# Retention in an fp32 two-block transformer kernel: the weighted values as three products of upper and lower parts

## The edit

The weighted values become products of parts.

- The values are held as an upper part (`rvh`, where `rv` was) and a lower part. The lower parts of heads 0 and 1 lie in `xn`, those of heads 2 and 3 in the part of `arena` that the rotation uses (`rtm`), both idle by then; for the latter VectorE waits for `rot_out`.
- ScalarE still copies each value bank, now to the upper part, and signals `hi_out` instead of freeing the bank. VectorE subtracts the upper part from the bank (`values_low`) and frees the bank with that instruction. The call for slot pair 8 stands in the loop over `c`, behind `ahead` of slot 0.
- TensorE makes the scores ahead of slot pair 14, no longer behind it. The banks of the scores, and those of slot pair 14, change with that: the scores have banks 4 to 7, pair 14 has banks 0 and 1.
- The decayed scores are split also: ScalarE writes four upper parts of 128x384, VectorE four lower parts.
- For each head `weighted` (three plain fp32 matmuls) becomes three calls of `product`, which is nine matmuls of 128x128 by 128x512.
- The table of decays is loaded ahead of slots 14 and 15.

```diff
@@ plan, retention
-        for c in (10, 12, 14):
+        for tt in range(TT):
+            his.take(k + "v", (8, tt))
+        for c in (10, 12):
             slot(k + "w", [c, c + 1])
             bank(k + "w", [(c, tt) for tt in range(TT)])
+            for tt in range(TT):
+                his.take(k + "v", (c, tt))
         tabs.take(k + "decay", 0, weight=16)
-        bank(k + "s", range(4))
+        bank(k + "s", range(4), True)
+        slot(k + "w", [14, 15])
+        bank(k + "w", [(14, tt) for tt in range(TT)])
+        for tt in range(TT):
+            his.take(k + "v", (14, tt))
@@ buffers
-        rv = area(6144, TT, 2048)
+        rvh = parted(6144, TT, 2048)
+        rvl = parted(4096, 4, 512)
         rg = area(10240, TT, 2048)
         rsd = area(14336, RH, MAP)
+        rpd = [parted(15872, RH, MAP), parted(14336, RH, MAP)]
+        def value_low(h, tt):
+            return xnr[:, tt, h * RDV:(h + 1) * RDV] if h < 2 else rvl[:, 2 * (h - 2) + tt, :]
@@ TensorE, retention
-                for c in (10, 12, 14):
+                def values(c):
                     token_pair([slots[k + "w", c + i] for i in range(2)], [banks[k + "w", (c, tt)] for tt in range(TT)])
+                values(10)
+                values(12)
                 wait(V["rot_out"], (8, 19)[n])
...
-                for c in range(8, 16, 2):
-                    for tt in range(TT):
-                        evacuated(pe, banks[k + "w", (c, tt)])
+                values(14)
...
                 for h in range(RH):
-                    in_sbuf(k + "s", [h])
+                    wait(V["scores_split"], 4 * n + h + 1)
+                    for tt in range(TT):
+                        evacuated(pe, banks[k + "w", (8 + 2 * h, tt)])
                     for tt in range(TT):
                         o, end = open_bank(banks[k + "o", 2 * h + tt])
-                        weighted(o[:, :], rsd[:, h, :], lambda kt: rv[:, kt, h * RDV:(h + 1) * RDV], tt, end)
+                        for kt in range(tt + 1):
+                            b = (0, P, 2 * P)[tt + kt]
+                            product(o[:, :], lambda i: rpd[i][:, h, b:b + P], lambda i: values_of(h, kt)[i],
+                                    kt == 0, kt == tt, end if kt == tt else None)
@@ ScalarE, retention
                 def values(c):
                     for tt in range(TT):
-                        copies(k + "w", (c, tt), rv[:, tt:tt + 1, (c - 8) * 256:(c - 6) * 256])
+                        u = banks[k + "w", (c, tt)]
+                        full(act, u)
+                        A(rvh[:, tt, (c - 8) * 256:(c - 6) * 256], bank[u.r][:, :], ACT.Copy).then_inc(V["hi_out"], 1)
...
                 for c in (10, 12, 14):
-                    for i in range(2):
-                        weights.ahead(slots[k + "w", c + i])
+                    weights.ahead(slots[k + "w", c])
+                    if c == 14:
+                        for h in range(RH):
+                            evacuated(act, banks[k + "s", h])
+                            A(rpd[0][:, h, :], rsd[:, h, :], ACT.Copy).then_inc(V["hi_out"], 1)
+                    weights.ahead(slots[k + "w", c + 1])
@@ VectorE, retention
+                def values_low(c):
+                    for tt in range(TT):
+                        u = banks[k + "w", (c, tt)]
+                        dve.wait_ge(V["hi_out"], his[k + "v", (c, tt)].uses + 1)
+                        TTO(value_low(c // 2 - 4, tt), bank[u.r][:, :], f32(rvh[:, tt, (c - 8) * 256:(c - 6) * 256]),
+                            ALU.subtract).then_inc(bank_read[u.r], 1)
                 for c in range(8):
                     weights.ahead(slots[k + "w", c])
+                    if c == 0:
+                        values_low(8)
                     rotated(c, 8 * n + c, cosr, sinr, n0, n0 + c)
-                for c in range(10, 16):
+                for c in range(10, 15):
                     weights.ahead(slots[k + "w", c])
...
+                    if c == 12:
+                        values_low(10)
+                        dve.wait_ge(V["rot_out"], (8, 19)[n])
+                    if c == 14:
+                        values_low(12)
...
+                for h in range(RH):
+                    dve.wait_ge(V["hi_out"], his[k + "s", h].uses + 1)
+                    TTO(rpd[1][:, h, :], rsd[:, h, :], f32(rpd[0][:, h, :]), ALU.subtract).then_inc(V["scores_split"], 1)
+                weights.ahead(slots[k + "w", 15])
+                values_low(14)
```

More of the change, by code:

```diff
@@ L370, in build @@
         x = sb("x", TT, D)
+        xn_at = -(-nc.sbuf_base // 32) * 32
         xn = sb("xn", TT, D)
+        xnr = nc.alloc_sbuf_tensor_at("xn_parts", [P, TT, D], F32R, offset=xn_at)
         spl = [sb(f"split{i}", 2 * DT * S, dt=F32R) for i in range(2)]
@@ L381, in build @@
         prows = trig[:, 2:4, :].rearrange("p a s -> p (a s)").rearrange("p (l a n) -> p l a n", l=DEPTH, a=2)
+        arena_at = -(-nc.sbuf_base // 32) * 32
         arena = sb("arena", 17408)
+        arenar = nc.alloc_sbuf_tensor_at("arena_parts", [P, 17408], F32R, offset=arena_at)
         bank = [ctx.enter_context(nc.psum_tensor(f"bank{r}", [P, 512], F32)) for r in range(NSUM)]
@@ L394, in area, with parted @@
             return a
+        def parted(at, *shape):
+            return arenar[:, at:at + int(np.prod(shape))].rearrange("p (a b) -> p a b", b=shape[1])
         ident = con[:, C_ID:C_ID + P]
@@ L472, in build, with values_of @@
         yT2 = parts(1, 0, 1, 2048, DT, S)
+        def value_low(h, tt):
+            return xnr[:, tt, h * RDV:(h + 1) * RDV] if h < 2 else rvl[:, 2 * (h - 2) + tt, :]
+        def values_of(h, tt):
+            return rvh[:, tt, h * RDV:(h + 1) * RDV], value_low(h, tt)
         def lru_part(i, g):
@@ L491, in build @@
                  "conv_scaled conv_done silu_done hid_ready hid_used relu_done rot_out gn_var gn_std ro_gated "
-                 "ry_ready lru_nl lru_gelu lru_exp lru_ratio lru_root lru_product lru_y mcT_ready ckv_squared ckv_var ckv_std cn_ready "
+                 "ry_ready scores_split lru_nl lru_gelu lru_exp lru_ratio lru_root lru_product lru_y mcT_ready ckv_squared ckv_var ckv_std cn_ready "
                  "mla_max mla_probs tab_full tab_free hi_out product_ready ln_mean ln_std ln_scaled trig_ready out_ready stored").split()
@@ L678, in retention @@
                 sp.dma_start(tab[:, 0:RH * MAP], I["decay"]).then_inc(V["tab_full"], 16)
-                for c in range(16, 24, 2):
+                for c in range(14, 24, 2):
                     values(c)
```

## The program it belongs to

```
q, k, v, g = split(x @ w_in)                       # 4 heads, dk 256, dv 512
q = rope(q);  k = rope(k) * dk ** -0.5
s     = einsum('bhid,bhjd->bhij', qi, ki) * intra_decay     # chunks of 128 tokens
inner = einsum('bhij,bhjv->bhiv', s, vi)
cross = einsum('bhid,bhdv->bhiv', qi * q_decay, state)
out   = inner + cross
y     = normalise(out per head) * gn_g * silu(g)
return y @ w_o
```

## Where the time went without the edit

| | us |
|---|---|
| median of 3 runs | 2062.28 |
| lowest and highest run | 2061.63, 2063.21 |
| the profiled execution, its own time | 2061.49 |
| its span | 2059.7 |
| TensorE busy | 2045.9 |
| VectorE busy | 1543.2 |
| ScalarE busy | 1054.0 |
| GpSimd busy | 171.0 |

### One profiled run, no edit

One profiled execution on the slowest core, in us unless ns is written; L12 is line 12 of the kernel. 1 busy time (PEld: TensorE's weight loads), 2 busy tenths in 40 slices (PEclk: granted clock), 3 DMA queues, 4 the chain that ended last, 5 costly groups with the idle time before them and its releaser, 6 DMA issues.

```text
span 2059.7 us, 26975 instructions
## 1 busy us (share of the span) xinstructions
PE 2045.9 (99%) x11155; PEld 1756.6 (85%) x11155; DVE 1543.2 (75%) x1705; ACT 1054.0 (51%) x1237; POOL 171.0 (8%) x94
## 2 busy tenths in 40 slices
PE   9999999999999999999999999999999999999998
PEld 7988888898988888778888988888888888788887
DVE  6988899789979767676766797666876667567665
ACT  5574655456556555455443665445644345455432
POOL 3001121020112105000000000000000006000000
PEclk9999999999999999999999999999999999999999
DMA  8544555564455556555655665655366656455653
GB/s 269 174 144 164 187 192 192 181 195 144 144 190 198 185 179 193 176 184 178 211 186 183 189 204 183 206 190 156 130 204 207 198 183 205 143 188 180 214 194 102
DMA packets 244597, 377.15 MB, mean 183 GB/s; under 512 B 14086, under 2 KB 179195, under 8 KB 244476
## 3 DMA queue, kind: packets, MB, share of 16 engines
q1 hardware_dynamic: 244332, 374.90, 55.3%
q10 hardware_dynamic: 144, 0.52, 0.1%
HBM read 374.35 MB, written 1.05 MB: 182 GB/s over the span
## 4 chain that ended last, share of the span: by engine, by line
PE 91%; DVE 4%; DVEq 2%; ACT 1%; DMA 1%; SPq 0%; issue 0%; ACTq 0%
PE bank L748 46%; PE acc L748 43%; PE bank L746 2%; DVEq L2129 1%; DVE slot_lo L2134 1%; DMA slot<-in_w_in 1%; ACT slot_hi L1596 1%; SPq L610 0%; PE acc L746 0%; DVE arena L1544 0%; DVE arena L2410 0%; DVEq L2412 0%; DVE arena L2242 0%; DVE arena L2529 0%; DVE arena L1561 0%
## 5 line engine op out<-in xcount | busy, mean ns | idle before, releaser
L2134 DVE TENSOR_TENSOR slot_lo<-slot,slot_hi 128x2048 fp32r<-128x2048 f32 (+1 forms) x343 | 787.8, 2303 | 271.4 <-ACT slot_hi L1596 269.7
L1596 ACT ACTIVATE slot_hi<-slot 128x2048 fp32r<-128x2048 f32 x342 | 648.5, 1904 | 379.5 <-DMA slot<-in_mlp_w 311.6
L748 PE MATMUL acc<-slot_hi,split 128*128 128x512 f32 x2236 | 711.6, 392 | 1.7 <-DVE split L2512 0.8
L748 PE MATMUL bank<-split,slot_hi 128*128 128x512 f32 (+1 forms) x2292 | 516.7, 365 | 0.3 <-ACT arena L1591 0.3
L748 PEld LDWEIGHTS acc<-slot_hi,split 128*128 128x128 f32 x2236 | 420.1, 188 | 89.8 <-issue 1.8
L748 PEld LDWEIGHTS bank<-split,slot_hi 128*128 128x128 f32 x2292 | 410.2, 189 | 67.7 <-issue 1.5
L748 PE MATMUL acc<-slot_lo,split 128*128 128x512 f32 x1118 | 436.0, 390 | 0.0
L748 PE MATMUL bank<-split,slot_lo 128*128 128x256 f32 x2022 | 304.9, 283 | 0.0
L748 PEld LDWEIGHTS bank<-split,slot_lo 128*128 128x128 f32 x2022 | 277.3, 191 | 9.0
L748 PEld LDWEIGHTS acc<-slot_lo,split 128*128 128x128 f32 x1118 | 210.3, 188 | 41.0 <-issue 1.0
L748 PE MATMUL bank<-slot_hi,split 128*128 128x512 f32 (+1 forms) x804 | 218.7, 380 | 0.6 <-DVE split L2167 0.3
(11 more groups left out here) (259 smaller groups left out, 1545.8 us busy)
## 6 DMA issues: line engine op xcount, KB each, us to landing
slot<-in_mlp_w SPq DMA_DIRECT2D x128, 1024.0 KB, 5.3
slot<-in_ret_w_in SPq DMA_DIRECT2D x48, 1024.0 KB, 5.2
slot<-in_w_up SPq DMA_DIRECT2D x40, 1024.0 KB, 5.1
slot<-in_w_in SPq DMA_DIRECT2D x37, 1024.0 KB, 5.2
slot<-in_w_down SPq DMA_DIRECT2D x22, 1024.0 KB, 4.8
slot<-in_ret_w_o SPq DMA_DIRECT2D x16, 1024.0 KB, 4.9
slot<-in_lru_w_in SPq DMA_DIRECT2D x10, 1024.0 KB, 5.6
slot<-in_w_out SPq DMA_DIRECT2D x8, 1024.0 KB, 4.9
```

The source lines that it names most:

```text
L748: i = nc.tensor.matmul(o, w, m, start=start, stop=stop)
L1596: A(whi[u.r][:, 0:u.cols], raw[u.r][:, 0:u.cols], ACT.Copy).then_inc(slot_hi[u.r], 1)
L2134: TTO(wlo[u.r][:, 0:u.cols], raw[u.r][:, 0:u.cols], f32(whi[u.r][:, 0:u.cols]), ALU.subtract)\
```

## Forecast, written ahead of the run

TensorE was taken as the bound, busy for 2045.9 of 2059.7 us. 2061.49 - 4.4 (products) + 7.3 + 2.8 (waits) + 2.0 (clock) = 2069.2 us; forecast 2069.5, range 2064 to 2073.5.

## Measured

The edit hardly moved the run time (+0.45%).

| | us |
|---|---|
| after the change, median of 6 runs (lowest, highest) | 2070.83 (2070.58, 2072.80) |
| before, median of 6 runs beside them (lowest, highest) | 2062.26 (2061.63, 2063.21) |
| ratio after to before, 95% interval | 1.0045 (1.0034 to 1.0056) |
| forecast | 2069.5, range 2064.0 to 2073.5 |
| span of the profiled execution, after and before | 2068.8 and 2059.7 |

What follows compares the result with a forecast made beforehand.

Steps and rivals of the forecast that it cites:

- The second wait: Start of second retention: TensorE waits 7.3 us for bank 0, freed by VectorE only behind slot 3's lower part.
- The first wait: First retention, slot 1: TensorE waits 2.8 us for bank 2, until VectorE has done slot 3's lower part and two subtractions.
- The clock: Behind the long wait in the second retention: matmuls at half rate cost 2.0 us, between 0 and 4; shorter wait, nothing.
- The products: Weighted values: nine matmuls of parts replace three plain fp32 ones, saving 0.54 us a head, taken as 4.4 us in all.
- The other new work: VectorE's subtractions, ScalarE's copies, score splits and earlier table load: hidden, costed at nothing, scores' parts ready 5 us ahead.
- The sum: Whole kernel, profiled execution's own time: 2061.49 - 4.4 + 7.3 + 2.8 + 2.0 = 2069.2 us.
- hidden waits: Rival, start of both retentions: bank opened later or freed sooner, both waits vanish, 2057.1 us; chance 0.06.
- The case with one wait in full and the clock up: Rival, start of the retentions: only one wait arises in full, the clock stays, 2059.9 or 2064.4 us; chance 0.10.
- The case with a full price of the clock behind both waits: Rival, both retentions: clock falls fully after long and short wait, 4 us each, 2075.2 us; chance 0.08.
- The case of late parts of the scores: Rival, ahead of head 0: score splits come late, some 3 us missing in each retention, 2075 us; chance 0.06.

Runs made afterwards that it cites:

- experiments one and two: One: changed kernel, values_low(8) ahead of weight slot 3's lower part in VectorE's list, 2063.38 us. Two: changed kernel, banks dealt otherwise so TensorE wants them later, 2056.90 us.
- experiment five: Changed kernel with banks dealt otherwise in the second retention alone, leaving only the wait in the first retention: 2061.57 us median of 11 runs.
- experiment six: Against the changed kernel with banks dealt otherwise in both retentions: weighted values again three plain fp32 matmuls per head, lower parts computed but unused; 2061.37 us.

## Afterwards

### Why the prediction was right

- **The second wait.** Forecast 7.3 us, measured 7.48. The reason was read from a wait of 0.28 us and the order of VectorE's list; experiments one and two took away the two ends of it, the late release and the early request, each by itself.
- **The first wait.** Forecast 2.8 us, measured 2.76.
- **The clock.** Forecast 2.0 us between bounds of 0 and 4.0, taken from the start of the program; measured 2.57 in the trace and about 2 by filling both waits. That the clock would fall was right; the size of 2.0 was a choice between the bounds, not worked out from how long the clock stays low, and that it came near is partly luck. The rule of the Trainium skill ("TensorE: Matmul & The Clock Gate", "Part 1: The HAM clock gate"), that the array falls back when left idle, holds here, and this time the granted clock shows it, 0.50. What I left at nothing was the shorter wait, "it could be as much again". In the profiled execution that was right. But in two of the six runs the time is 2072.5 and 2072.8, some 2 us above the other four, and in experiment five 6 of 11 runs with such a wait alone had a lower mean clock. That this is what sets those two runs apart was not traced; their mean clock is 0.996, but so is that of a run at 2070.80.
- **The products.** Forecast 4.4 us, measured 3.9 between starts in the trace and in the profiled executions of experiment six, and 4.5 by its medians, which cannot tell the two apart. By the trace the term was 0.5 us too large: the spacing of matmuls that read these buffers is 0.232 us and not 0.227, which is 0.05 us for a head and 0.4 in all, and I had rounded 4.3 up to 4.4 for the sake of the modelled ends, which nothing bears out.
- **The other new work.** Forecast nothing. The lower parts of the scores were ready at 849.04 plus 1.97, 851.0 us, and head 0 began at 857.07, so the cover was 6.1 us where I had worked out 5:

```profile
846.97 1.94 DVE L2844 TENSOR_TENSOR arena<-acc,tab 128x384 f32<-128x384 f32 x4
849.04 1.97 DVE L2849 TENSOR_TENSOR arena_parts<-arena,arena_parts 128x384 fp32r<-128x384 f32 x4
```

- **The sum.** 2069.2 on the profiled execution's own time, which measured 2070.58: the difference of 1.4 us is 0.6 of clock, 0.5 of products by their starts, 0.1 of waits, and 0.2 us that I did not trace one by one; the other waits of TensorE grew by 0.3.

The rivals: hidden waits did not come, because a strict order cannot use VectorE's idle time ahead of slot 3's lower part. The case with one wait in full and the clock up was not met either; experiment one built a case with one wait of 3.53 us, and there the clock fell in the trace, and experiment five one with the short wait alone, whose profiled execution kept the clock up and took 2061.24 us. The case with a full price of the clock behind both waits, 2075.2 us, did not come: the slowest run is 2072.80, and in the trace the short wait cost nothing beyond its length. The case of late parts of the scores falls by the cover of 6.1 us above.

### What to carry to other kernels

When an operation on a ring buffer is moved from one engine to another, look at what stands ahead of it in the new engine's list at that moment, and at who opens the same buffer next; a subtraction of 0.7 us cost 7.5 us of TensorE's time since it stood behind a split that waited for a DMA. A small wait on the very resource that a change touches, 0.28 us here, tells where to look. Dealing the banks in another order undid the damage without moving a single instruction of VectorE, and where TensorE is the bound, a wait can cost more than its length, here 2.6 us on top of the long one.

### What the runs showed of the hardware that was not expected

- A wait of TensorE of 3.53 us brought the granted clock to 0.50 and cost 2.5 us more (6.18 us for work of 3.7), as much as one of 7.76 us did (6.28 us). In three traces with a wait of 2.6 to 2.8 us it stayed at 1.00; 6 of 11 runs with such a wait alone had a mean clock of 0.997 or 0.998, against none of the 9 without.
- 33 matmuls whose result nobody reads kept the clock at 1.00 through a delay of 7.6 us.
- At the start of the program matmuls take about twice their time while the granted clock reads 1.00; in mid-program the same doubling comes with 0.50.
- The first matmul of parts behind plain fp32 ones holds the next back for 0.63 us instead of 0.23.
